# Hybrid encoder with expert-choice experts: the final normalization done inside the last expert's steps

**Profile.** One profiled execution on the slowest core, in us unless ns is written; L12 is line 12 of the kernel. 1 busy time (PEld: TensorE's weight loads), 2 busy tenths in 40 slices (PEclk: granted clock), 3 DMA queues, 4 the chain that ended last, 5 costly groups with the idle time before them and its releaser, 6 DMA issues. The chain is left out here.

```text
span 3390.6 us, 60112 instructions
## 1 busy us (share of the span) xinstructions
PE 3086.6 (91%) x24116; PEld 3007.8 (89%) x24116; DVE 1712.6 (51%) x3152; ACT 1363.0 (40%) x2323; POOL 722.0 (21%) x498
## 2 busy tenths in 40 slices
PE   7999999798859999839999999999999999999970
PEld 6999999788848888729999999999999999999970
DVE  6222000188845665455555565555555555555537
ACT  6311111288843434204444444444444444444422
POOL 1456400044303221310101111011101110011216
PEclk9999999899979999959999999999999999999995
DMA  4333322356463334225656666666666666666635
GB/s 135 115 127 130 124 67 63 123 142 174 113 194 105 120 108 133 83 82 161 194 192 201 187 186 195 194 197 184 198 195 192 182 189 199 201 184 189 193 90 213
DMA packets 497704, 530.24 MB, mean 156 GB/s; under 512 B 77224, under 2 KB 462136, under 8 KB 494032
## 3 DMA queue, kind: packets, MB, share of 16 engines
q1 hardware_dynamic: 413504, 433.01, 41.4%
q0 software_dynamic: 81680, 85.77, 9.7%
q10 hardware_dynamic: 2304, 8.39, 0.6%
HBM read 440.10 MB, written 86.66 MB: 155 GB/s over the span
## 5 line engine op out<-in xcount | busy, mean ns | idle before, releaser
L2154 DVE TENSOR_TENSOR moe_w_lo<-moe_stage,moe_w_hi 128x2048 fp32r<-128x2048 f32 (+1 forms) x320 | 651.3, 2075 | 332.8 <-ACT moe_w_hi L2097 332.1
L2005 PE MATMUL moe_sums<-moe_x_lo,moe_w_hi 128*128 128x258 f32 x3072 | 755.2, 284 | 0.9 <-DVE moe_x_lo L2170 0.9
L2006 PE MATMUL moe_sums<-moe_x_hi,moe_w_hi 128*128 128x258 f32 x3072 | 751.0, 282 | 0.0
L2005 PEld LDWEIGHTS moe_sums<-moe_x_lo,moe_w_hi 128*128 128x128 f32 x3072 | 582.4, 190 | 1.2 <-DVE moe_x_lo L2170 1.2
L2006 PEld LDWEIGHTS moe_sums<-moe_x_hi,moe_w_hi 128*128 128x128 f32 x3072 | 581.5, 189 | 0.0
L2097 ACT ACTIVATE moe_w_hi<-moe_stage 128x2048 fp32r<-128x2048 f32 (+1 forms) x320 | 539.1, 1732 | 21.6 <-DMA moe_stage<-in_w_e_down 13.8
L2010 PE MATMUL moe_sums<-moe_x_hi,moe_w_lo 128*128 128x258 f32 x3072 | 431.3, 283 | 0.0
L100 PE MATMUL inp_proj<-inp_h_hi,inp_w_lo 128*128 128x344 f32 x1248 | 401.7, 322 | 5.1 <-DVE inp_w_lo L425 2.8
L101 PE MATMUL inp_proj<-inp_h_lo,inp_w_hi 128*128 128x344 f32 x1248 | 401.3, 322 | 0.0
L102 PE MATMUL inp_proj<-inp_h_hi,inp_w_hi 128*128 128x344 f32 x1248 | 400.3, 321 | 0.0
L2010 PEld LDWEIGHTS moe_sums<-moe_x_hi,moe_w_lo 128*128 128x128 f32 x3072 | 393.6, 189 | 0.0
(11 more groups left out here) (232 smaller groups left out, 5388.5 us busy)
## 6 DMA issues: line engine op xcount, KB each, us to landing
moe_stage<-in_w_e_gate SPq DMA_DIRECT2D x96, 1024.0 KB, 5.1
moe_stage<-in_w_e_up SPq DMA_DIRECT2D x96, 1024.0 KB, 7.0
moe_stage<-in_w_e_down SPq DMA_DIRECT2D x128, 768.0 KB, 9.4
mrg_gate<-u_t SPq DMA_DIRECT2D x56, 256.0 KB, 3.2
inp_w_stage<-in_w_in SPq DMA_DIRECT2D x26, 512.0 KB, 6.0
u_t<-inp_u_out SPq DMA_DIRECT2D x11, 1032.0 KB, 5.0
u_t<-inp_early SPq DMA_DIRECT2D x11, 1032.0 KB, 4.7
inp_early<-in_x SPq DMA_DIRECT2D x16, 512.0 KB, 3.4
```

Of the source, the lines that this page charges most:

```text
L2005: pe.matmul(out, w, x_lo[:, k, :], start=first and n == 0, stop=False)
L2006: pe.matmul(out, w, x_hi[:, k, :], start=False, stop=False)
L2154: dve.tensor_tensor(w_lo[:, s, :w], stage[:, s, :w], w_hi[:, s, :w].bitcast(F32), ALU.subtract).then_inc(w_lo_made, 1)
```

**Old kernel.**

| quantity | value |
| --- | --- |
| time, median of three runs | 3387.8 us |
| the profiled execution: its time, its span | 3392.33 us, 3390.6 us |
| TensorE busy in the span | 3086.6 us (91%) |
| VectorE busy | 1712.6 us (51%) |
| ScalarE busy | 1363.0 us (40%) |
| GpSimd busy | 722.0 us (21%) |
| moved by DMA | 530.24 MB, mean 156 GB/s |
| weight tile loads, median from issue to landing | 5.1 us (gate), 7.0 us (up), 9.4 us (down) |

**Reference program.**

```python
def expert_choice_moe(h, w_router, w_gate, w_up, w_down):
    B, L, _ = h.shape                                # L = 2064: 16 meta tokens, then 2048
    cap = CAPACITY_FACTOR * L // N_EXPERTS           # 258 tokens for each of 16 experts
    aff = jax.nn.softmax(jnp.einsum('bld,de->ble', h, w_router).astype(jnp.float32), axis=-1)
    g, idx = lax.top_k(jnp.swapaxes(aff, 1, 2), cap)
    bidx = jnp.arange(B)[:, None, None]
    xg = h[bidx, idx]
    a = jnp.einsum('becd,edf->becf', xg, w_gate)
    b = jnp.einsum('becd,edf->becf', xg, w_up)
    y = jnp.einsum('becf,efd->becd', jax.nn.silu(a) * b, w_down)
    y = y * g[..., None].astype(y.dtype)
    return jnp.zeros_like(h).at[bidx, idx].add(y)

def reference(x, meta, ...):
    h = layer_norm(jnp.concatenate([m, x], axis=1), ln0_g, ln0_b)
    mix = hybrid_mixer(h, ...)
    h = layer_norm(DEEPNORM_ALPHA * h + mix, ln1_g[l], ln1_b[l])
    ffn = expert_choice_moe(h, w_router[l], w_e_gate[l], w_e_up[l], w_e_down[l])
    h = layer_norm(DEEPNORM_ALPHA * h + ffn, ln2_g[l], ln2_b[l])
    return h[:, N_META:]
```

**Change tried.**

`last_norm` is gone. The tiles of `total` are loaded once the rows of expert 14 have been added, during the steps of expert 15, into six places that other tiles held before. VectorE takes their statistics, GpSimd the power, ScalarE normalizes in place, VectorE (GpSimd for the first six) multiplies by the gain, GpSimd adds the bias, and ScalarE's queue stores the tile. The dictionary `TILES_OF_STEP` says in which step of expert 15 each tile's statistics are taken. Expert 14's rows are turned three halves a step in place of two. Expert 15's 258 rows of `total` are gathered into the staging places in step 8; after the last step its result is added to them, the rows are normalized, and three indirect transfers write them over the rows of `out`, with meta tokens left out by a bound on the index.

```diff
+LAST = N_EXPERTS - 1
+OUT_TILES = SEQ // P
+OUT_SLOTS = 6
+POOL_SCALED = 6
+TILES_OF_STEP = {3: (0, 1), 4: (2, 3), 5: (4, 5), 6: (6, 7, 8), 7: (9, 10, 11), 8: (12, 13, 14), 9: (15,)}
...
+        def slot_of_unit(u):
+            return u % OUT_SLOTS if u < OUT_TILES else OUT_SLOTS + u - OUT_TILES
+        def rows_of_unit(u):
+            return P if u < OUT_TILES else R
+        def unit_data(u):
+            if u >= OUT_TILES:
+                k = u - OUT_TILES
+                return stage[:R, k // 2, D_MODEL * (k % 2):D_MODEL * (k % 2 + 1)]
+            k = u % OUT_SLOTS
+            if k < 2:
+                return one_hot_place[:, D_MODEL * k:D_MODEL * (k + 1)]
+            return x_rows[:, 2, :] if k == 2 else y_rows[:, k - 3, :]
+        def turned_in_step(e, step):
+            n = 3 if e == LAST else 2
+            return range(2 * S)[n * step:n * step + n]
...
+                with sp.Fori(1, LAST) as e:
                     for q in range(ROUNDS):
                         load(e, q, first=False)
+                def load_tile(t):
+                    slot = t % OUT_SLOTS
+                    if t >= OUT_SLOTS:
+                        sp.wait_ge(tile_stored[slot], 16 * (t // OUT_SLOTS))
+                    sp.dma_start(unit_data(t), dram["total"][N_META + P * t:N_META + P * (t + 1), :]).then_inc(tile_loaded[slot], 16)
+                load(LAST, 0, first=False)
+                load(LAST, 1, first=False)
+                sp.wait_ge(x_turned, KD * N_EXPERTS)
+                for row, name in enumerate(("ln2_g", "ln2_b")):
+                    sp.dma_start(gain_rows[:, row, :], dram[name].rearrange("(a d) -> a d", a=1).to_broadcast([P, D_MODEL])
+                                 ).then_inc(gains_loaded, 16)
+                load(LAST, 2, first=False)
+                sp.wait_ge(picked_done, N_EXPERTS)
+                sp.wait_ge(scattered, 16 * S * LAST)
+                for t in range(OUT_SLOTS):
+                    load_tile(t)
+                load(LAST, 3, first=False)
+                load_tile(6)
+                load_tile(7)
+                load(LAST, 4, first=False, which=range(2))
+                load_tile(8)
+                load_tile(9)
+                load(LAST, 4, first=False, which=range(2, 4))
+                for t in range(10, OUT_TILES):
+                    load_tile(t)
...
+                def normalize(u):
+                    n, k = rows_of_unit(u), slot_of_unit(u)
+                    act.wait_ge(shift_ready, u + 1)
+                    act.activation(unit_data(u), unit_data(u), ACT.Identity, bias=ln[:n, k, 5:6],
+                                   scale=ln[:n, k, 4:5]).then_inc(normed, 1)
+                def store_tile(t):
+                    act.wait_ge(tile_ready, t + 1)
+                    act.dma_start(out[P * t:P * (t + 1), :], unit_data(t)).then_inc(tile_stored[t % OUT_SLOTS], 16)
...
+                            if e == LAST:
+                                for t in TILES_OF_STEP.get(2 * q + pair - 1, ()):
+                                    normalize(t)
+                                for t in TILES_OF_STEP.get(2 * q + pair - 2, ()):
+                                    store_tile(t)
...
+                normalize(OUT_TILES - 1)
+                for t in TILES_OF_STEP[8]:
+                    store_tile(t)
+                normalize(OUT_TILES)
+                store_tile(OUT_TILES - 1)
+                for u in range(OUT_TILES + 1, UNITS):
+                    normalize(u)
+                for k in range(OUT_SLOTS):
+                    act.wait_ge(tile_stored[k], 16 * len(range(k, OUT_TILES, OUT_SLOTS)))
...
+                def statistics(u):
+                    n, k, data = rows_of_unit(u), slot_of_unit(u), unit_data(u)
+                    if u < OUT_TILES:
+                        dve.wait_ge(tile_loaded[k], 16 * (u // OUT_SLOTS + 1))
+                    else:
+                        dve.wait_ge(y_scaled, 2 * S * LAST + 2 * (u - OUT_TILES) + 2)
+                    for half in range(2):
+                        dve.bn_stats(stats[:n, k, 6 * half:6 * half + 6],
+                                     data[:, BANK * half:BANK * (half + 1)]).then_inc(half_stats, 1)
+                    dve.wait_ge(half_stats, 2 * u + 2)
+                    dve.memset(stats_tick[:], 0.0)
+                    dve.bn_aggr(ln[:n, k, 0:2], stats[:n, k, :]).then_inc(mean_var, 1)
+                    dve.wait_ge(mean_var, u + 1)
+                    dve.tensor_scalar(ln[:n, k, 2:3], ln[:n, k, 1:2], ALPHA * ALPHA, LN_EPS, ALU.mult, ALU.add
+                                      ).then_inc(eps_added, 1)
+                def factors(u):
+                    n, k = rows_of_unit(u), slot_of_unit(u)
+                    dve.wait_ge(rstd_ready, u + 1)
+                    dve.tensor_scalar(ln[:n, k, 4:5], ln[:n, k, 3:4], ALPHA, None, ALU.mult).then_inc(factor_ready, 1)
+                    dve.wait_ge(factor_ready, u + 1)
+                    dve.scalar_tensor_tensor(out=ln[:n, k, 5:6], in0=ln[:n, k, 0:1], scalar=-1.0, in1=ln[:n, k, 4:5],
+                                             op0=ALU.mult, op1=ALU.mult).then_inc(shift_ready, 1)
+                def scale_unit(u):
+                    n, data = rows_of_unit(u), unit_data(u)
+                    if u == POOL_SCALED:
+                        dve.wait_ge(gains_loaded, 32)
+                    dve.wait_ge(normed, u + 1)
+                    dve.tensor_tensor(data, data, gain_rows[:n, 0, :], ALU.mult).then_inc(dve_scaled, 1)
+                def finish_row(u):
+                    scale_unit(u)
+                    dve.wait_ge(dve_scaled, u - POOL_SCALED + 1)
+                    dve.tensor_tensor(unit_data(u), unit_data(u), gain_rows[:R, 1, :], ALU.add).then_inc(row_ready, 1)
+                def add_output(s):
+                    if s == 0:
+                        dve.wait_ge(rows_gathered, 16 * S)
+                    for half in range(2):
+                        v = 2 * s + half
+                        at = unit_data(OUT_TILES + s)[:, BANK * half:BANK * (half + 1)]
+                        dve.wait_ge(y_turned, 2 * S * LAST + v + 1)
+                        dve.scalar_tensor_tensor(out=at, in0=turned[:R, v % 2, :], scalar=gain_now[:, s:s + 1], in1=at,
+                                                 op0=ALU.mult, op1=ALU.add).then_inc(y_scaled, 1)
+                def output_rows():
+                    dve.wait_ge(scattered, 16 * S * LAST)
+                    dve.tensor_scalar(beyond[:], token_next[:], N_META - 0.5, BEYOND, ALU.is_lt, ALU.mult).then_inc(index_step, 1)
+                    dve.wait_ge(index_step, 1)
+                    dve.scalar_tensor_tensor(out=token_out[:], in0=token_next[:], scalar=-float(N_META), in1=beyond[:],
+                                             op0=ALU.add, op1=ALU.add).then_inc(index_step, 1)
...
+                            tiles = TILES_OF_STEP.get(2 * q + pair, ()) if e == LAST else ()
+                            turning = TILES_OF_STEP.get(2 * q + pair - 1, ()) if e == LAST else ()
+                            for t in tiles:
+                                statistics(t)
                             if is_down(q):
+                                for t in turning:
+                                    if t >= POOL_SCALED:
+                                        scale_unit(t)
+                                for t in tiles:
+                                    factors(t)
                                 if following:
                                     tokens_low(e + 1, (2 * step, 2 * step + 1))
                                 continue
                             hidden_features(e, q, pair)
+                            for t in tiles:
+                                factors(t)
+                            if e == LAST and step == 2 * UP_ROUNDS - 1:
+                                output_rows()
...
-                for v in range(2 * S):
-                    output(N_EXPERTS - 1, v)
+                rows = range(OUT_TILES, UNITS)
+                add_output(0)
+                statistics(rows[0])
+                scale_unit(OUT_TILES - 1)
+                add_output(1)
+                statistics(rows[1])
+                factors(rows[0])
+                add_output(2)
+                statistics(rows[2])
+                factors(rows[1])
+                finish_row(rows[0])
+                factors(rows[2])
+                finish_row(rows[1])
+                finish_row(rows[2])
...
+                def rstd(u):
+                    n, k = rows_of_unit(u), slot_of_unit(u)
+                    pool.wait_ge(eps_added, u + 1)
+                    pool.tensor_tensor(ln[:n, k, 3:4], ln[:n, k, 2:3], minus_half[:n], ALU.pow).then_inc(rstd_ready, 1)
+                def finish_tile(t):
+                    data = unit_data(t)
+                    if t < POOL_SCALED:
+                        pool.wait_ge(normed, t + 1)
```

(149 more changed lines are left out.)

2 lines of the change are left out of this document (1 added, 1 removed).

**Effect.** The edit hardly moved the run time (+0.37%).

The changed kernel took 3402.2 us (median of six runs, 3399.3 to 3404.2 us) against 3388.4 us for the kernel before on the same chip: a ratio of 1.0037, with a 95% interval from 1.0024 to 1.005. It is slower by 14 us by the medians, 12.5 us by the ratio. On the chip the removed stage of 76.6 us is gone, and more than that has come back. The profiled execution after has a span of 3402.6 us, before 3390.6 us.

What follows compares the result with a forecast made beforehand. TensorE was taken to bound the kernel until 3286 us, then a 104.6 us tail; 3388 - 104.6 + 36 + 8 + 25 = 3352 us, plus 4 us for the gather, gave 3356 us, between 3332 and 3378 us.

Steps and rivals of the forecast that it cites:

- The short end: After TensorE's last product: of a 104.6 us tail some 36 us stay, with about 22 us of VectorE and 12 us for the write.
- The stall at the first tile: Step 4 of expert 15: VectorE waits for a tile held by expert 14's last addition; TensorE stalls 5 to 10 us.
- The late steps: Late steps of expert 15: waits for stores of earlier tiles delay VectorE's low weights; 25 us, including the load and store queue.
- 4 us for the gather: On GpSimd, the gather of the last expert's rows stands ahead of three tiles; 4 us added.
- The round of a place: Six places make each three-tile group a serial round, about 30 us, TensorE waiting; end 3395 us; chance of slower 0.06.
- VectorE's free time: Under expert 15's steps after 3226 us: 61.6 us of tile work against 36 us free; six tiles' gain goes to GpSimd.

**Why the prediction was wrong.**

The prediction was 3356 us, 32 us faster; the kernel took 3402.2 us, 14 us slower. The main cause is that the work on the 16 tiles does not fit under the last expert's steps. With no tiles at all the changed kernel took 3323.7 us, 2.0% or 67 us less than before; with them it took 0.37% more than before. So the tiles cost 79 us, more than the change can save. The largest part of these 79 us that a single edit takes away is GpSimd's gain and bias on whole tiles: with these on one column the kernel took 3373.6 us, 0.59% less than before the change (33 us less than after it).

**The short end: right without tiles, by some luck, and not in the changed kernel.** The step was that of the 104.6 us behind TensorE's last product some 36 us would stay. With no tiles 34.1 us lay behind it. But the parts were others than the sum's 22 us of VectorE and 12 us of landing: VectorE took 10 us, another 10 us passed until GpSimd had issued the three transfers, and the last landed in 12 us. In the changed kernel 71 us lay behind TensorE's last product, as tile work stands there too. The largest wait of all is in this part: VectorE stood still for 19.3 us until tile 15 was loaded. Its load waited for the store of tile 9, whose bias GpSimd added only behind the powers (the -1/2 power of the variance) of tiles 12 to 14 and the gather.

**The stall at the first tile: right in size, only part of its reason.** It was put at 5 to 10 us of TensorE in step 4, since the first tile waits for expert 14's additions. TensorE stood for 9.0 us, and the load did wait for these additions. But with the first three tiles read ahead of that wait TensorE still stood for 6.9 us, as tile loads issued 19 us earlier took up to 20.4 us to land. The kernel took 4 us less by its ratio, which is within the noise.

**The late steps: wrong, and this is the step that failed.** The prediction put 25 us on them, with 8 us for the stall and 4 us for the gather: 37 us for all that the tiles do. Measured is 79 us, by the traces about 41 us ahead of TensorE's last product and 37 us behind it. Three parts of it were looked at:

- GpSimd's work was priced as if it held nobody. The prediction gave GpSimd the gain of six tiles as a relief for VectorE, at 2.3 us each, and the bias of all tiles as free. It took VectorE's time for the tiles from the old stage, where the same holding was already in the mean of 0.94 us for a one-column operation, and did not charge it to the expert's own operations. In the kernel after, 22 GpSimd operations of 2.3 to 3.9 us hold VectorE's operations with two inputs in SBUF: a 258-column subtraction takes up to 2.46 us in place of 0.43, and the operation that makes a tile's shift, on one column, 1.19 us on average in place of 0.16. With GpSimd filling the same tiles and reading nothing, for 42 us in place of 58.6, this stretching was gone and the kernel took 3377.8 us, 29 us less than after. The Trainium skill, "SBUF — State Buffer", section "Who interferes with whom", says that a VectorE instruction with two SBUF inputs contends with a GpSimd instruction that reads SBUF, but not with one that only writes it. The traces agree: held with both inputs in SBUF (2.46 us), not held with one in PSUM (0.42 us), not held beside fills (0.43 us).
- The round of a place was named as the strongest way to a slower kernel, at 30 us for each group of three tiles and an end at 3395 us, with a chance of 0.06. The last two rounds came out so: VectorE starts on tiles 6, 9, 12 and 15 at 3284.0, 3297.5, 3327.7 and 3356.5 us, so 13.5, 30.2 and 28.8 us apart. A place is used again after 44 to 59 us. With tiles 6 to 15 not loaded and tiles 0 to 9 not stored the kernel took 3381.6 us, 23 us less than after. So the named rival was in good part what happened, and its chance was set too low.
- The rest is 26 us when the two parts above and the early start are taken away together (0.9881 of the time before, against 0.9803 with no tiles). It is the remaining tile work of VectorE and ScalarE in program order ahead of TensorE's weights, and, in that kernel, a gather issued too late to hide, for which VectorE waits 8.8 us. These two were read from traces and not tried alone.

Taken away together, the first two parts and the early start give 53 us; their gains alone add up to 4 + 23 + 33 = 60 us. The difference is within the noise, so whether they overlap stays open. Another order of the same work, such as the last tiles in earlier steps or the gather behind tile 9's bias, was not tried.

**VectorE's free time was a poor measure.** The prediction set 61.6 us of tile work against 36 us free. But VectorE works through a fixed order, so each wait for a tile, a power or GpSimd also delays the low weights behind it. TensorE waited 15.4 us at one such place. The granted clock of the two late stretches was 0.83 and 0.74, where it had been 1.00 from 3226 to 3286 us before; these are means over time at both levels of the clock, which fell behind TensorE's waits. It did not set the time: from 3209 us on no matmul lies on the chain that ended last.

**What to carry to other kernels.**

Before work is moved under a stage, look at what each engine's operations do to its neighbour there: one with two SBUF inputs on VectorE beside whole-tile GpSimd work took up to 6 times its own length here with 258 columns and up to 15 times with one. The profile of the old stage had shown it, in a small operation whose mean (0.94 us) was far above its shortest (0.18 us). Count free time per step and in program order, not per stage: a load that an in-order engine waits for ahead of the critical engine's inputs turns into idle time of that engine. With few places for many tiles, work out one place's full round (load, statistics, power, normalize, gain, bias, store) against the step time before choosing how many steps apart a place is used again.

**What the runs showed of the hardware that was not expected.**

- An operation on 128 x 1 elements took up to 2.37 us on VectorE beside a GpSimd operation with two SBUF inputs, and 0.16 us beside GpSimd fills. Statistics of 512 columns, with one input, stayed at 0.68 us in both. A copy of 86 x 3 elements, which has one input, took 2.32 us while GpSimd worked on a tile, 0.74 us beside a fill, and 0.15 us with GpSimd on one column.
- It goes both ways: GpSimd's operation on a tile took 2.4 us mostly and 3.9 us where VectorE made low weights at the same time (from 3292 to 3300 us).
- Indirect additions of 86 rows took 11.4 to 22.7 us to land, indirect plain writes of as many rows 6.1 to 12.2 us.
- The third transpose of a step waits until VectorE has emptied one of the two PSUM places: TensorE lost 3.5 us in steps 0 and 1 with three halves turned in place of two, in every version of the changed kernel.
